# TensorE's loop over feed-forward chunks 1 to 6 written out as straight code

### Which function is being tuned?

```python
D_MODEL = 2048; D_FF = 4 * D_MODEL      # 256 prompt rows + 8 * 16 sample rows = 384 rows
def merge_and_ffn(...):
    ...                                  # projections, attention, pooling, gates: before the feed-forward
    h = rmsnorm(x, g_ffn_pre)            # (384, 2048) over both groups of rows
    z = jnp.square(jax.nn.relu(h @ w_ff1))          # (384, 8192)
    return x + rmsnorm(z @ w_ff2, g_ffn_post)       # (384, 2048)
```

### Which lines change?

On TensorE alone, the `Fori` loop of two iterations becomes a Python loop, so that its body is written into the program twice, with constants where the loop had register values. The other engines' loops stay as they are.

```diff
             chunk(0, 0, 0)
-            with pe.Fori(0, 2) as i:
+            for i in range(2):
                 for j in range(3):
                     chunk(1 + j, i, i * 3 + (1 + j))
             chunk(NCHUNK - 1, 0, NCHUNK - 1)
```

### What did one profiled run look like?

The page is one execution under the profiler, slowest core; times in us unless marked ns, Lnnn a source line. Parts: engine busy times, 40 slices in busy tenths (PEclk is TensorE's granted clock), DMA queues, the critical chain, the costliest instruction groups (busy, mean ns, idle before and its releaser), DMA issues.

```text
span 1923.1 us, 27718 instructions
## 1 busy us (share of the span) xinstructions
PE 1895.8 (99%) x10426; PEld 1749.3 (91%) x10426; DVE 1088.5 (57%) x1457; ACT 765.1 (40%) x1046; POOL 247.1 (13%) x304
## 2 busy tenths in 40 slices
PE   7999999999999999999999999999999999999998
PEld 7999999989999999887989889899799898998996
DVE  5664444443334334437684775856847758658556
ACT  4443434342323323325443443434434434344332
POOL 1463233220000102000010000100100001001000
PEclk9999999999999999999999999999999999999999
DMA  7458788845434435543585483673944936738641
GB/s 211 118 139 196 182 196 150 201 128 132 131 122 130 126 127 208 171 136 124 161 205 183 114 242 121 153 208 88 224 157 99 255 128 149 206 99 199 207 153 66
DMA packets 222988, 305.18 MB, mean 159 GB/s; under 512 B 16337, under 2 KB 139441, under 8 KB 221200
## 3 DMA queue, kind: packets, MB, share of 16 engines
q1 hardware_dynamic: 195056, 235.98, 42.1%
q0 software_dynamic: 27808, 67.55, 15.6%
HBM read 278.52 MB, written 10.23 MB: 150 GB/s over the span
## 4 chain that ended last, share of the span: by engine, by line
PE 97%; DVE 2%; ACT 0%; issue 0%; DMA 0%; DVEq 0%; SPq 0%; ACTq 0%
PE ps L610 19%; PE ps L611 19%; PE ps L612 19%; PE ps L1083 7%; PE ps L1085 7%; PE ps L1084 7%; PE ps L637 4%; PE ps L636 4%; PE ps L638 4%; PE ps L790 1%; PE ps L856 0%; PE ps L807 0%; PE ps L778 0%; PE ps L861 0%; PE ps L817 0%
## 5 line engine op out<-in xcount | busy, mean ns | idle before, releaser
L610 PE MATMUL ps<-ht_hi,w_hi 128*128 128x384 f32 x2000 | 676.7, 338 | 7.1 <-DVE ht_lo L1709 3.4
L611 PE MATMUL ps<-ht_lo,w_hi 128*128 128x384 f32 x2000 | 670.5, 335 | 0.0
L612 PE MATMUL ps<-ht_hi,w_lo 128*128 128x384 f32 x2000 | 670.4, 335 | 0.0
L1664 DVE TENSOR_TENSOR w_lo<-w_raw,w_hi 128x1024 fp32r<-128x1024 f32 x181 | 232.9, 1290 | 341.6 <-ACT w_hi L1168 341.4
L610 PEld LDWEIGHTS ps<-ht_hi,w_hi 128*128 128x128 f32 x2000 | 377.2, 189 | 9.6 <-issue 5.5
L611 PEld LDWEIGHTS ps<-ht_lo,w_hi 128*128 128x128 f32 x2000 | 377.2, 189 | 0.5
L612 PEld LDWEIGHTS ps<-ht_hi,w_lo 128*128 128x128 f32 x2000 | 377.0, 188 | 0.0
L1168 ACT CAST w_hi<-w_raw 128x1024 fp32r<-128x1024 f32 x181 | 189.5, 1051 | 281.3 <-PE ps L612 224.1
L2213 DVE TENSOR_TENSOR w_lo<-w_raw,w_hi 128x1024 fp32r<-128x1024 f32 x170 | 206.9, 1222 | 129.9 <-ACT w_hi L1577 129.3
L1577 ACT CAST w_hi<-w_raw 128x1024 fp32r<-128x1024 f32 x170 | 178.4, 1052 | 235.4 <-PE ps L612 121.4
L2213 DVE TENSOR_TENSOR w_lo<-x_raw,w_hi 128x1024 fp32r<-128x1024 f32 x159 | 193.7, 1222 | 103.5 <-ACT w_hi L1577 99.1
(11 more groups left out here) (319 smaller groups left out, 1954.8 us busy)
## 6 DMA issues: line engine op xcount, KB each, us to landing
w_raw<-in_w_ff_dram SPq DMA_DIRECT2D x136, 512.0 KB, 6.5
w_raw<-in_w_in_dram SPq DMA_DIRECT2D x130, 512.0 KB, 7.1
x_raw<-in_w_ff_dram SPq DMA_DIRECT2D x120, 512.0 KB, 6.7
w_raw<-in_w_out_dram SPq DMA_DIRECT2D x32, 512.0 KB, 4.1
kc<-in_cache_k_dram POOLq DMA_DIRECT2D x8, 1024.0 KB, 11.9
vc<-in_cache_v_dram POOLq DMA_DIRECT2D x8, 1024.0 KB, 11.9
w_raw<-in_w_attn_up_dram SPq DMA_DIRECT2D x16, 512.0 KB, 3.6
w_raw<-in_w_ff_dram POOLq DMA_DIRECT2D x14, 512.0 KB, 6.6
```

What stands on the lines that cost most here:

```text
L610: pe.matmul(out, wh[:, k, cols], x_hi[:, kk, :], start=(kk == 0), stop=False)
L611: pe.matmul(out, wh[:, k, cols], x_lo[:, kk, :], start=False, stop=False)
L612: last = pe.matmul(out, wl[:, k, cols], x_hi[:, kk, :], start=False, stop=(kk == k_last))
L1664: nc.vector.tensor_tensor(w_lo[:, u % RING, :], w_raw[:, u % RAWS, :], f32(w_hi[:, u % RING, :]), ALU.subtract).then_inc(lo_ready, 1)
```

### What were the times without the change?

| What | Value |
|---|---|
| time, median of 3 runs | 1925.33 us (1925.15 to 1925.82) |
| the profiled execution's own time | 1924.64 us |
| its span in the profile | 1923.1 us |
| PE busy (TensorE matmul) | 1895.8 us (99%) |
| DVE busy (VectorE) | 1088.5 us (57%) |
| ACT busy (ScalarE) | 765.1 us (40%) |
| POOL busy (GpSimd) | 247.1 us (13%) |
| share of PE in the chain that ended last | 97% |
| mean granted TensorE clock | 0.995 |

### Faster or slower?

New time over old: 1.0067, so slower.

The changed kernel takes 1936.81 us (median of 5 runs, 1934.54 to 1939.76) where the kernel before takes 1925.33 us; the ratio is 1.0067, with a 95% interval of 1.0056 to 1.0079. The kernel became slower by about 11.5 us.

What follows compares the result with a forecast made beforehand. The prediction took TensorE to bound the kernel in chunks 1 to 6. Its sum was 1925.3 us less 5.1 us at the backward branch, 1920.2 us; it predicted 1920.3 us, range 1918.3 to 1922.8.

Steps and rivals of the forecast that it cites:

- the 5.1 us at the branch: TensorE's backward branch, chunks 3 to 4: 26 matmuls missing from a window, at 0.196 us each, gained by removing the branch.
- the 3.08 us stall: TensorE after chunk 3's last matmul: read as the branch bringing in new instructions, not a VectorE wait; to go.
- the slow matmuls behind the stall: First matmuls after the pause, at about half rate with granted clock 0.97: the other 2 us, to go with the branch.
- Constants instead of register values: TensorE's waits inside the loop: become waits on constants, given no gain because TensorE is already full there.
- The other engines' branches: ScalarE and VectorE keep theirs, delaying chunk 4's third unit; in time for TensorE, a slip costs tenths of a us.
- the same half microsecond: Chunk 4's third unit: low part done at 1401.13, TensorE wants it at 1401.6, in time by half a microsecond.
- The way to the other side: Straight code makes TensorE pause in three places instead of one: two further 5.1 us losses, 1935 us; slower given 0.04.

### Why was the prediction wrong?

The prediction was 1920.3 us, 5.1 us less than the kernel before, with a range from 1918.3 to 1922.8; the change measured 1936.81 us against 1925.33.

- **The main cause of the outcome is the length of TensorE's program, not what it executes.** With the loop kept and 1900 matmuls added that are never executed, the kernel took 1944.09 us, 20.4 us more than the kernel before on the same chip, and attention ended 21.3 us late; in the changed kernel it ends 19.5 us late. With 20 instead of 1900 it took 1923.53 us, so that it is not the added branch. With 3800 instructions added to ScalarE's program instead it took 1923.26 us, so that more instructions on another engine need not do it; only this one length was tried there.
- **The way from there to the time**: between about 40 and 200 us part of the packets takes much longer at the same bytes (DMA engines busy 0.77 of the time instead of 0.42, between 40 and 80 us). Weights come late, and so does the attention bias, which goes through device memory: 6.24 us for the write and 5.84 us for the read before, 15.20 and 13.89 us after. TensorE waits 4.3 us behind the weights and twice, 8.1 us together, behind the bias, and its granted clock falls from 1.00 to a mean of 0.91 in the two windows from 120 to 200 us. Of the 20.3 us that it falls behind between 139 and 422 us, 12.4 us are these waits. The other 7.9 us are what is left; that they are the half clock behind each wait is an estimate, from the lower mean clock of these windows.
- **The step that failed** is the one that was not written down: the sum had one term, the 5.1 us at the branch, and took every stage before the changed code as fixed, because its instructions stay the same. They did stay the same, but the transfers that they wait for did not, and that stage lost 19.5 us. The range was built around that one term and had no room for the stage that lost most.
- **The mechanism of the term itself was right.** The prediction read the 3.08 us stall between the third and the fourth of the six feed-forward chunks in the loop as TensorE's backward branch and not as the addition on VectorE that the row named, since the wait asks for an addition that was done six microseconds earlier. Without the branch the stall is gone, and with the loop kept in the long program it is still 3.1 us. In the stall a 16-KB packet of instructions is fetched; in the changed kernel it comes 2.8 us before TensorE gets there. The Trainium skill, "Runtime: NRT & Kernel Launch", section "Instruction fetch mechanics", says that instructions are prefetched in sequence and that a taken branch to code that isn't at hand stalls until it is fetched; the trace agrees, with 3.08 us on TensorE. ScalarE and VectorE have 5.05 us and 3.90 us of idle time at their branches, which can hold other waits too.
- **Its size was read from one trace, and a little low.** The prediction counted 26 matmuls missing from a window of 126 us and priced them at the mean of the window, 0.196 us, for 5.1 us. The window ends among matmuls of 512 columns, which start 0.23 us apart, so that the 26 are 6.0 us, which is what the traces laid side by side give. But half of that, the slow matmuls behind the stall, is not always there: the kernel with 20 matmuls never executed keeps the loop, stalls for 3.15 us and goes on at full clock, and its branch costs 3.4 us.
- **Constants instead of register values gave nothing, as forecast**: the changed kernel is 19.47 us behind before chunk 1 and 19.40 us behind at the end of chunk 3.
- **The other engines' branches stayed harmless**, as the prediction had it: the first of the two weight conversions that VectorE makes behind its branch is done at about 1420.6 us, TensorE, at full clock since it began the fourth chunk at 1412.78 us, comes to it at 1421.1 us, and no wait is there. The prediction had given it the same half microsecond.
- **The way to the other side had the right size by the wrong mechanism.** It said that twice the straight code might make TensorE pause for instructions twice more, for 1935 us. No such pause is there: TensorE is busy for 126.00 of 126 us in each of the six windows from 1010 to 1766 us, which hold nearly all of the code that was a loop. That the time came out near 1935 us is a coincidence.

What stays open is how the length reaches the transfers. It is no simple growth: 950 added matmuls cost 29.8 us in attention, 1900 cost 21.3, and the longest program, with 5744 more than before, 11.5. It isn't the place of the kernel's own scratch either, as far as making it 5 MB longer can move it (1937.35 us with that). Dependence on where TensorE's program falls in device memory, beside the data, would fit, but the trace shows no addresses and no run here moved the inputs. Nor was a long program found that is fast; the six longer ones were all slow.

### What carries over to other kernels?

A forecast of straight code for a loop needs two terms: what the branch costs where it is (here 3 us of stall, and up to as much again of half clock, which not every trace with the loop shows), and what the longer program does to stages that the diff doesn't touch. Lay the two traces side by side instruction by instruction: the offset shows at once in which stage time is gained and lost, and here the largest step was more than 800 us ahead of the first changed instruction. Code that never runs, put behind a branch that is never taken, separates the length of a program from its execution. Where the effect of length is irregular, as here, one length that does nothing says little, and several are needed.

### What did the runs show of the hardware that was not expected?

- Adding 950 to 5744 matmuls to TensorE's program slowed transfers that run long before them: attention came 11.5 to 38.7 us later, in every one of the runs and on three chips, although in two of those kernels none of the added code is executed. Adding 3800 instructions to ScalarE's program did nothing (ratio 1.0001), at the one length tried.
- The effect is not monotone in the length: kernel before with 950 added, 1956.43 us; with 1900 added, 1944.09 us.
- The stall at a loop's backward branch is steady on TensorE, 3.0 to 3.2 us in five traces, but what it does to the clock is not: the granted clock of the next 5 us was 0.50 in the kernel before and 1.00 with 20 matmuls added that are never executed, so that one branch cost 3.3 to 6.2 us.
- The Trainium skill, "Runtime: NRT & Kernel Launch", section "Instruction fetch mechanics", says that a long kernel need not fit into the engine's memory because it is streamed. Of the streaming the trace agrees: straight code ran through chunks 3 and 4 without a gap. It is not free for that: 1900 matmuls that are never executed cost 20.4 us, in another stage.
